# Matmul order in the cross attention of the sample group: one sequence at a time instead of four in turn

**Profiler page.** One profiled execution on the slowest core, in us unless ns is written; L12 is line 12 of the kernel. 1 busy time (PEld: TensorE's weight loads), 2 busy tenths in 40 slices (PEclk: granted clock), 3 DMA queues, 4 the chain that ended last, 5 costly groups with the idle time before them and its releaser, 6 DMA issues. The chain is left out here.

```text
span 1973.3 us, 27321 instructions
## 1 busy us (share of the span) xinstructions
PE 1838.2 (93%) x11416; PEld 1563.2 (79%) x11416; DVE 890.8 (45%) x1855; ACT 504.9 (26%) x1079; POOL 249.9 (13%) x110
## 2 busy tenths in 40 slices
PE   8999987489998899999887999999999999999997
PEld 6889975367676556566673669999999999999997
DVE  6422131487876463100241235555454555545557
ACT  7321000078887110000230122111011111101121
POOL 0011100000000000000000012232233223223320
PEclk9999999699999899999999999999999999999999
DMA  5123467311120302211308001110111011011102
GB/s 186 57 66 83 152 183 221 100 55 55 55 89 21 130 0 83 88 43 43 128 1 320 0 1 48 65 65 22 44 64 54 12 64 65 22 44 65 54 16 88
DMA packets 97439, 145.52 MB, mean 74 GB/s; under 512 B 40541, under 2 KB 73501, under 8 KB 95421
## 3 DMA queue, kind: packets, MB, share of 16 engines
q1 hardware_dynamic: 93230, 140.62, 21.0%
q10 hardware_dynamic: 4088, 3.17, 0.5%
HBM read 132.69 MB, written 14.19 MB: 74 GB/s over the span
## 5 line engine op out<-in xcount | busy, mean ns | idle before, releaser
L1784 PE MATMUL ps<-ff_in_high,ff_weights_low 128*128 128x352 f32 x1056 | 342.6, 324 | 0.0
L1784 PE MATMUL ps<-ff_in_high,ff_weights_high 128*128 128x352 f32 x1056 | 340.2, 322 | 0.0
L1784 PE MATMUL ps<-ff_in_low,ff_weights_high 128*128 128x352 f32 x1056 | 338.0, 320 | 0.0
L1784 PEld LDWEIGHTS ps<-ff_in_high,ff_weights_high 128*128 128x128 f32 x1056 | 198.8, 188 | 0.3
L1784 PEld LDWEIGHTS ps<-ff_in_low,ff_weights_high 128*128 128x128 f32 x1056 | 198.3, 188 | 0.2
L1784 PEld LDWEIGHTS ps<-ff_in_high,ff_weights_low 128*128 128x128 f32 x1056 | 198.1, 188 | 0.0
L1988 DVE TENSOR_TENSOR x<-ps,x 128x352 f32<-128x352 f32 x216 | 113.3, 524 | 134.6 <-PE ps L1802 134.6
L1753 POOL TENSOR_TENSOR ff_weights_low<-ff_weights,ff_weights_high 128x1024 fp32r<-128x1024 f32 x44 | 105.9, 2407 | 450.9 <-ACT ff_weights_high L1884 450.9
L1802 PE MATMUL ps<-ff_act_high,ff_down_high 128*128 128x352 f32 (+1 forms) x496 | 158.3, 319 | 0.2
L1802 PE MATMUL ps<-ff_act_high,ff_down_low 128*128 128x352 f32 (+1 forms) x496 | 156.6, 316 | 0.0
L1802 PE MATMUL ps<-ff_act_low,ff_down_high 128*128 128x352 f32 (+1 forms) x496 | 156.5, 315 | 0.0
(11 more groups left out here) (305 smaller groups left out, 3164.7 us busy)
## 6 DMA issues: line engine op xcount, KB each, us to landing
ff_weights<-in_w_up SPq DMA_DIRECT2D x22, 512.0 KB, 4.3
ff_weights<-in_w_gate SPq DMA_DIRECT2D x22, 512.0 KB, 4.4
ff_down<-in_w_down SPq DMA_DIRECT2D x22, 512.0 KB, 3.5
top<-in_mem_kt SPq DMA_DIRECT2D x7, 1024.0 KB, 12.3
top<-in_mem_v SPq DMA_DIRECT2D x5, 1024.0 KB, 17.8
x<-in_xt SPq DMA_DIRECT2D x3, 1408.0 KB, 10.1
x<-in_pool_cmp SPq DMA_DIRECT2D x32, 128.0 KB, 3.0
big<-in_pool_cmp SPq DMA_DIRECT2D x32, 128.0 KB, 2.7
```

What stands on the lines that cost most here:

```text
L1784: last = nc.tensor.matmul(K.bank[3 * s + x][:, 0:b - a], wt[:, s, ws], h[:, k, a:b], start=k + n == 0, stop=k == KD - 1 and n == 2)
```

**Old kernel.**

- time, median of 3: 1975.34 us (1975.15 to 1978.17)
- profiled execution: time 1975.15 us, span 1973.3 us
- TensorE matmul busy: 1838.2 us, 93%
- TensorE weight load busy: 1563.2 us, 79%
- VectorE / ScalarE / GpSimd busy: 890.8 / 504.9 / 249.9 us
- mean granted TensorE clock: 0.974

**Task.**

```python
def _cross_attend(h, mk, mv, p):
    n, t = h.shape[:2]                       # samples: n = 8, t = 4
    q = (h @ p['w_xq']).reshape(n, t, XA_HEADS, XA_HEAD_DIM)        # 4 heads of 256
    logits = jnp.einsum('nthd,nmhd->nhtm', q, mk).astype(jnp.float32) * XA_HEAD_DIM ** -0.5
    pr = jax.nn.softmax(logits, axis=-1).astype(mv.dtype)
    o = jnp.einsum('nhtm,nmhd->nthd', pr, mv).reshape(n, t, D_MODEL)
    return o @ p['w_xo']
```

**Change tried.** Both loop nests are turned over. In the product with the keys, the sequence x becomes the outer loop and the chunk c the inner one; in the product with the values, x becomes the outer loop and the output half b and chunk m the inner ones. So all matmuls of one sequence, which write the same 32 rows, follow one another. Each wait for a transfer stands at the start of its sequence, and each count (used keys, finished values) rises when its sequence is through.

```diff
                 if half:
                     pe.wait_ge(exps, half)
-                for c in range(KD):
-                    for x in range(4):
-                        n = 4 * half + x
-                        if c == 0:
-                            pe.wait_ge(k_came[n], 16)
+                for x in range(4):
+                    n = 4 * half + x
+                    pe.wait_ge(k_came[n], 16)
+                    for c in range(KD):
                         last = nc.tensor.matmul(K.bank[0][32 * x:32 * x + 32, 0:MEM], qbd[:, c, n, :], kr[n][:, c, :],
                                                 start=c == 0, stop=c == KD - 1)
-                        if c == KD - 1:
-                            last.then_inc(k_used, 1)
+                    last.then_inc(k_used, 1)
...
                 pe.wait_ge(taken, half + 1)
-                for b in range(2):
-                    for m in range(2):
-                        for x in range(4):
-                            n = 4 * half + x
-                            if b + m == 0:
-                                pe.wait_ge(v_came[n], 16)
+                for x in range(4):
+                    n = 4 * half + x
+                    pe.wait_ge(v_came[n], 16)
+                    for b in range(2):
+                        for m in range(2):
                             last = nc.tensor.matmul(K.bank[2 + b][32 * x:32 * x + 32, :], pt[:, m, 32 * x:32 * x + 32],
                                                     vr[n][:, m, b * 512:(b + 1) * 512], start=m == 0, stop=m == 1)
-                            if b + m == 2:
-                                last.then_inc(pv, 1)
+                    last.then_inc(pv, 1)
```

**Effect.** The kernel now needs 1.1% more time.

| | before | after |
|---|---|---|
| time, median | 1975.24 us (1974.19 to 1978.17) | 1996.8 us (1995.51 to 1998.75) |
| profiled execution: time | 1975.15 us | 1999.25 us |
| profiled execution: span | 1973.3 us | 1997.4 us |
| mean granted TensorE clock | 0.974 | 0.968 |
| TensorE matmul busy | 1838.2 us | 1869.9 us |

The kernel is slower by a ratio of 1.0107 (1.009 to 1.0126), 21.6 us in the medians. The forecast was slower by some 31 us, 2006.0 us with a range from 2002.5: the way is right, the size is not.

A forecast was written before the change was run, and what follows sets the result against it. The prediction took TensorE's own work in the sample group's cross attention as the bound: products of 13.7 us plus gaps start the projection at 1109.1 instead of 1078.93, 30 us later, so 2006.0 us, range 2002.5 to 2013.0.

The forecast's parts named there:

- The main cause: Cross attention of the sample group: 16 passes in a row use one quarter while three idle, so 64 passes take 13.7 us.
- The step that failed: Key and value products: passes of one quarter hold back all others until through, 13.7 us for each half's product.
- the next quarter running ahead: Rival in cross attention: earlier starts remove waits, stage ends as before or 2 us sooner; faster 0.01, same 0.01.
- The hidden transfers: Cross attention: slower products cover earlier waits, keys until 1061.34 and values until about 1071.5, so under four times 10.2 us.
- The gaps between the products: Between cross-attention products: softmax and transposition 2.9 us, copy and transposes 2.4 us, then 3.7 us until the projection.
- A drop within the stage: TensorE clock in cross attention, 0.80 of full from 1046 to 1063 before: a drop could add 2 to 6 us.
- the prediction's dearest case: Cross attention: a quarter-filled array held at half clock throughout would add some 50 us.

**Why the prediction was wrong: right way, wrong size.**

**The main cause was right: matmuls that write the same 32 rows do not run side by side.** The kernel before sent neighbouring matmuls to four different 32-column quarters of the array, and a half's 64 key passes (two to each float32 matmul) took 3.66 us. With one sequence at a time they took 11.5 us. The 32 value passes of a half took 10.5 us; going round the four sequences, with their values there and at full clock, they take 3.6 us, as measured with only the keys changed. The stage, from the first key pass to the output projection, grew from 36.5 to 55.9 us, 19.4 of the 24.1 us by which the profiled executions differ (the medians differ by 21.6). What passes must share to be kept apart is the quarter and not the sum in PSUM: half of a sequence's value passes add into one bank and half into another, and they still follow one another every 0.43 us. The Trainium skill, "TensorEngine Tiling (Array Packing)", section Theoretical Speedup, gives up to 4 times where the small dimension, here the 32 columns of the stationary operand, is 32 or less; the traces show 3.1 times between 3.66 and 11.5 us, since the slow order is not fully serial either.

**The step that failed: a half's products were put at 13.7 us each.** The prediction took a sequence's 16 passes as holding back all that follows until the last one, 64 slots of 0.213 us, a slot being the time of one pass in one quarter. The trace shows the next sequence starting when the previous one has four passes left: 12 slots apart, not 16. That makes 3 x 12 + 16 = 52 slots, 11.1 us and some tenths at the ends, for the keys, and 3 x 4 + 8 = 20 slots of 0.427 us, 8.5 us, for the values. Measured: 11.5 us for the keys, 8.9 us for the values where they kept full rate (in the kernel that changes only the values), and 10.5 us in the changed kernel, whose clock was near half for some 3 us of each value product. At full rate the four products would have been 14 us shorter than forecast (estimate: twice 13.7 - 11.5 and twice 13.7 - 8.9); the half clock gave some 3 of them back. They came out 10.8 us shorter, 44.0 us instead of 54.8, and this is the whole error in the stage: 30.2 - 10.8 = 19.4 us, as measured. The forecast of 2006.0 us stood another 0.5 us above its own sum, 1975.3 + 30.2. The prediction named the next quarter running ahead, but only as all or nothing and as a way to a kernel that is not slower, at a chance of 0.01 each for faster and same; in part, it is what happened, and the range had no room for it.

**The run length decides, and the experiments show its rule.** Key passes of one sequence in a row, and the time of 64 of them: 2 passes 3.66 us, 4 passes 3.72, 8 passes 8.17, 16 passes 11.5. Up to four passes of one quarter are taken ahead; what is longer delays every next quarter by the excess, at every change. The count is for each quarter and not for all together: with four passes in a row all four quarters still run side by side. With both products in such runs the kernel took 1973.19 us against 1973.49, ratio 0.9999 (0.999 to 1.0009). The Trainium skill, "TensorE: Matmul & The Clock Gate", section The mechanism, has matmuls start and end strictly in program order. The starts here do not: in the changed kernel the first pass of sequence 2, at 1048.36 us, comes before passes of sequence 1 at 1048.57, 1048.79 and 1049.00 that stand ahead of it in the program. The measurement decides for the starts; the ends in the profile are modelled and are not compared.

**The hidden transfers were right.** The prediction said that the slower products would cover the waits for keys and values. Before, TensorE waited in this stage for the last keys until 1061.34 us, and for the last values until 1071.57; after the change no wait for a transfer is left in either product. That is why the stage grew by 19.4 us where its four products grew by more: 7.8 us for each half's keys and, against 3.6 us without waits, 6.9 for each half's values. The same slack makes the parts add up to less than the whole: with only the keys one sequence at a time the stage took 42.3 us (5.8 more), with only the values 38.7 us (2.2 more), with both 55.9 (19.4 more). The first changes use up the waits, and the next ones pay in full.

**The gaps between the products were right.** Softmax and transposition: 2.9 us forecast, 2.9 measured; copy and transposes 2.4 and 2.3; the end of the stage 3.7 and 3.7.

**The clock was only partly foreseen.** A drop within the stage was given 2 to 6 us; it cost some 1.6 in each value product (10.5 us against 8.9), but such a drop stood in the first value product before as well. Outside the stage, which the prediction left alone, the start of the projection lost 1.7 us and the last sums 2.3 us to 1.2 GHz. These two are no fixed price of the change: in the other kernels the projection took either 114.5 to 114.6 or 116.1 to 116.3 us, the latter also in the kernel with runs of four passes, whose time is the same as before. Whether they come with the order or with the single execution is not shown. Each kernel was traced once; the kernel before alone ran at mean granted clocks from 0.968 to 0.975; and the stage starts between 1038.85 and 1043.48 us in the six traces, although the program ahead of it is the same in all. So the 24.1 us between the two traces are read with some us of such spread, while the 19.4 in the stage are accounted for pass by pass. A clock of one half for as long as a single quarter works, the prediction's dearest case, did not come: the second half's keys kept 0.213 us a pass.

Whether the four passes are counted as passes or as two float32 matmuls stays open; no kernel with another number of passes to a matmul was run.

**What to carry to other kernels.**

By these runs, float32 matmuls that use only 32 columns should change quarter after at most four passes (two matmuls); beyond that every extra pass holds back the quarters behind it. A strictly alternating order is not needed: with two matmuls of a sequence together the kernel's time did not change (ratio 0.9999). Where a stage is paced by its transfers, price a slower engine by what is left after the waits it covers, and expect two such changes together to cost more than the sum of each alone (here 19.4 us in the stage against 5.8 and 2.2).

**What the runs showed of the hardware that was not expected.**

- TensorE takes up to four passes of a busy quarter ahead and lets later ones for another quarter start before them: the first pass of the next sequence starts beside the fourth-last pass of the one before, three slots before that one's last start, 0.64 us for 256 columns and 1.28 us for 512.
- The four quarters run at full rate with two matmuls in a row to each: 64 passes in 3.72 us, against 3.66 with one.
- The granted clock fell to near one half for 3 to 4 us at the start of the projection in three of the six traces and not in the other three, at a cost of 1.5 to 1.7 us. In all six TensorE had only eight transposes to do in the 3.7 to 3.9 us before, so that alone does not decide it.
